# One-column roots ahead of eight norms, and two modulation slices ahead of the first projection

## The chip, the cores and the metric

The kernel runs on one core of a Trainium2 chip. Its engines each work through an instruction queue of their own: TensorE (PE in the profile; PEld is its weight load), VectorE (DVE), ScalarE (ACT), GpSimd (POOL), and SyncE (SP), which here issues nearly all DMA transfers. They meet at semaphores only. The metric is the time of one execution on the device in microseconds (us); lower is better.

## What is computed

The reference is two transformer blocks on a sequence of 256 tokens of 1024 features. The first block mixes tokens in three ways (stick-breaking attention, a convolution, a state-space model), reads a memory by cross-attention and ends in a gated FFN. The second block is modulated by a condition `c`: its scales and shifts come from one product with the large matrix `w_mod`; it mixes with mLSTM and gated linear attention and ends in a PEER layer (16384 experts). What matters for the change are the norms and the modulation:

```python
def rms_norm(x, g):
    y = xf * lax.rsqrt(jnp.mean(xf * xf, axis=-1, keepdims=True) + EPS)
...
h = rms_norm(x, norm_mix_g[l])
p = h @ w_in[l]
...
cond = jax.nn.silu(c)
cond_ctx = jax.nn.silu(c_ctx)
mod = (cond @ w_mod[layer] + b_mod[layer])[:, None, :]
mod_c = cond_ctx @ w_mod[layer] + b_mod[layer]
```

The modulation depends on `c` and `c_ctx` alone, so its products can be made at any time before the second block.

## The kernel before, in words

Activations lie with features on the partitions: `x` and `h` are eight slices of 128 features by 256 tokens. A projection (`project`) is 16 matmuls of 128 x 256 for one 1 MB block of weights (the profile counts two instructions for each f32 matmul).

**Weights.** All weight blocks go through a ring of six slots of 1 MB. TensorE's program asks for them with `weights(name, i)`, which appends to a list `items`; the SyncE program walks that same list and issues the transfers in its order. From the seventh on, each waits until TensorE has released the block that was in its slot six places before. So the order in which TensorE's program names weights is the order of the transfers. Ahead of the list come the parameters `par` and the four parts of `x`; the state-space matrices and the memory `mem` are issued between the first and the second block.

**Norms.** ScalarE squares the slices (`squares_by_pair`), TensorE sums them over the features with a matrix of ones (`part_of_sum`, `whole_sum`), ScalarE takes the root (`std_of`), VectorE the reciprocal, and then VectorE writes the normed slices one by one. `std_of` waits for TensorE's sum (`s.product(key)`) and then issues the root. ScalarE holds one table of functions at a time; the compiler puts an `ACT_TABLE_LOAD` directly ahead of the first instruction that needs another one. Square and Copy need none.

**The start.** TensorE: the sum for the first norm (`mix_sum`); the projections `u`, `conv_b`; the sum for the memory's norm; `conv_a`; small transposes and products for the state-space model (`b_t`, `bu`); the values `v`; the queries and keys `qk`. The products `u`, `conv_b`, `conv_a` need the normed slices of `h` (`h_mix`). VectorE runs the convolution's 62 taps (L1254) behind `conv_a`, and then the state-space scan, at whose end `states_ready` stands.

**The modulation.** `w_mod` has 24 slices (1 MB each; 8 for each of three rows). `mod_items(count)` does the next `count` of them, four matmuls of 32 x 512 each, into banks of PSUM of their own; they are strewn over TensorE's program. The first waits for `cond_ready`, the two Silus of ScalarE (`cond`), which stand behind the memory's norm. The first five slices stand between the norms of the queries and the state-space output `ssm_y`: two, then the second block of the memory's keys (`mem_keys(1)`), then three.

Every product takes the next of four PSUM banks in turn (`begin`) and waits until the engine that reads the bank's former product has taken it.

Of the kernel before, what the change touches and what calls it, by code (L numbers as in the profile page):

```python
# [7 lines left out]
ACT = mybir.ActivationFunctionType  # L8
# [6 lines left out]
P = 128  # L15
# [90 lines left out]
def program(nc, d):  # L106
# [4 lines left out]
    with ExitStack() as ctx:  # L111
        def sb(name, shape, dt=F32):
            t = ctx.enter_context(nc.sbuf_tensor(name, shape, dt))
            return t[tuple(slice(0, n) for n in shape)]

        def sem(name):
            return ctx.enter_context(nc.semaphore(name))
# [3 lines left out]
        par = sb("par", [P, NPAR])  # L121
        ones = sb("ones", [P, P])
        eps = sb("eps", [P, 1])
        mod = sb("mod", [P, 6, KD, 2])
        gain = sb("gain", [P, 3, KD])
        assert COLS["norm2_g"][0] + 6 == T and COLS["normf_g"][0] >= T
# [29 lines left out]
        def cols(name):  # L156
            at, n = COLS[name]
            return par[:, at:at + n]
# [4 lines left out]
        cond = area.take(KD, 32)  # L163
# [135 lines left out]
        def flag(name):  # L299
            if name not in flags:  # L300
                flags[name] = sem(name)
            return flags[name]
# [48 lines left out]
        def _(pe):  # L351
# [6 lines left out]
            def begin(key, *takers, upper=0):  # L358

                before = plan.add(key, takers, upper=upper)  # L360
                if before is not None:
                    after(before)
                return ps[:, plan.bank[key], :]

            def weights(name, i, width=SLOT):

                n = len(items)
                items.append((name, i, width))
                released.append(None)
                open_items.append(n)  # L370
                pe.wait_ge(in_ring[n % RING], 16 * (n // RING + 1))
                return ring[:, n % RING, 0:width]

            def release():
                for n in open_items:
                    released[n] = plan.count
                open_items.clear()

            def mm(out, lhsT, rhs, start=True, stop=True):
                return nc.tensor.matmul(out, lhsT, rhs, start=start, stop=stop, skip_group_check=True)  # L380

            def project(key, takers, name, i, rhs, nk=KD, halves=2, n=T, upper=0):

                bank = begin(key, *takers, upper=upper)
                w = weights(name, i, halves * nk * P).rearrange("p (m k c) -> p m k c", m=halves, k=nk)
                for m in range(halves):
                    for k in range(nk):
                        last = mm(bank[:, m * n:(m + 1) * n], w[:, m, k, :], rhs(k), k == 0, k == nk - 1)
                last.then_inc(made, 1)
                release()  # L390
# [22 lines left out]
            def part_of_sum(bank, key, i):  # L413

                pe.wait_ge(flag(key + "_squares"), i + 1)
                for k in (2 * i, 2 * i + 1):
                    last = mm(bank[:, 0:T], ones, sq[:, k, :], k == 0, k == KD - 1)
                return last

            def whole_sum(bank, key, last):  # L420

                plan.add(key, ("act",))
                assert ps[:, plan.bank[key], :] == bank
                last.then_inc(made, 1)

            def arriving(name):

                seen = [0]

                def rhs(k):  # L430
                    if k == seen[0]:
                        pe.wait_ge(flag(name), k + 1)
                        seen[0] = k + 1
                    return h[:, k, :]

                return rhs
# [12 lines left out]
            def mod_items(count):  # L449

                for n in range(mod_at[0], mod_at[0] + count):
                    r, k = n // KD, n % KD
                    if n == 0:
                        pe.wait_ge(flag("cond_ready"), 1)
                    w = weights("w_mod", n)
                    for j in range(4):
                        last = mm(mod_sum[32 * j:32 * j + 32, r, :], cond[:, k, :], w[:, 512 * j:512 * j + 512],
                                  k == 0, k == KD - 1)
                    plan.add(("mod", n), (), banked=False)
                    last.then_inc(made, 1)  # L460
                    release()
                mod_at[0] += count
# [10 lines left out]
            for i in range(4):  # L473
                last = part_of_sum(bank, "mix_sum", i)
            whole_sum(bank, "mix_sum", last)
            project("u", ("dve",), "w_in", 8, arriving("h_mix"))
            project("conv_b", ("act",), "w_in", 7, hk)
            pe.wait_ge(flag("squares_ready"), 1)
# [31 lines left out]
            def mem_keys(i):  # L510
                project(("xk", i), ("act",), "xa_wk", i, ok)
# [30 lines left out]
            conv_spread()  # L542
            mod_items(2)
            mem_keys(1)
            mod_items(3)
            pe.wait_ge(flag("states_ready"), 1)
            bank = begin("ssm_y", "dve")
            for c in range(NS):
# [196 lines left out]
            for j in range(FB // 2):  # L745
# [3 lines left out]
                for i in range(2):  # L749
                    n = 2 * j + i  # L750
                    pe.wait_ge(flag("hid_split"), n + 1)
                    for m in range(KD):
                        c = slice(m * P, (m + 1) * P)
# [392 lines left out]
        def _(dve):  # L1146
# [402 lines left out]
            def short_conv(dst, src, c):  # L1549
                w0, w1, w2 = (col("conv_w", 8 * j + c) for j in range(3))  # L1550
                link(v.tensor_scalar(dst, src, w1, None, ALU.mult))
                spans = []
                if dst.shape[1] == 2 * T:
                    spans.append((dst[:, 1:T], src[:, 0:T - 1], dst[:, 0:T - 1], src[:, 1:T]))
                    dst, src = dst[:, T:2 * T], src[:, T:2 * T]
                d4, s4 = (t.rearrange("p (r n) -> p r n", n=64) for t in (dst, src))
                spans.append((d4[:, :, 1:], s4[:, :, :-1], d4[:, :, :-1], s4[:, :, 1:]))
                for d1, s1, _, _ in spans:
                    last = v.scalar_tensor_tensor(d1, s1, w0, d1, ALU.mult, ALU.add)
                link(last)  # L1560
                for _, _, d1, s1 in spans:
                    last = v.scalar_tensor_tensor(d1, s1, w2, d1, ALU.mult, ALU.add)
                return last
# [326 lines left out]
        def _(act):  # L1890
            a_ = nc.scalar.activation
            s = Steps(act, "act")

            def squares(dst, src):
                return a_(dst, src, ACT.Square)

            def std_of(key, count, n=T, at=0):

                bank = s.product(key)
                s.took(key, a_(std[:, at, 0:n], bank[:, 0:n], ACT.Sqrt, bias=eps[:, :], scale=1.0 / count))  # L1900

            def copy_out(key, dst, src=None, scale=1.0):
                bank = s.product(key)
                s.took(key, a_(dst, bank if src is None else src(bank), ACT.Copy, scale=scale))  # L1904
# [9 lines left out]
            def squares_by_pair(key, added):  # L1914

                for i in range(4):
                    added(i)
                    pair = slice(2 * i, 2 * i + 2)
                    squares(sq[:, pair, :], x[:, pair, :]).then_inc(flag(key + "_squares"), 1)

            squares_by_pair("mix_sum", lambda i: s.wait(f"x_loaded{i}", 16))
            s.wait("constants_ready", 1)
            std_of("mix_sum", D)
            s.wait("turn_ready")
            for i in (6, 7):
# [15 lines left out]
            bank = s.product("conv_b")  # L1941
            s.took("conv_b", a_(glu_e, halves(bank), ACT.Sigmoid))
            std_of("mem_sum", D, T, 1)
            a_(cond[:, :, 0], cols("c"), ACT.Silu)
            a_(cond[:, :, 1], cols("c_ctx"), ACT.Silu).then_inc(flag("cond_ready"), 1)
            copy_out("b_t", bb_t.rearrange("p i a s -> p (i a s)"))
            for c in range(NS):
                copy_out(("bu", c), bu[:, :, c, :], halves)
# [21 lines left out]
            s.after("ln_mean", "dve")  # L1970
            squares(glu_e, conv).then_inc(flag("conv_squares_ready"), 1)
            std_of("qk_sum", SB_D, 512, 0)
            s.wait("states_ready")
            mem_keys(0)
# [558 lines left out]
```

## Time and profile before

| | us |
|---|---|
| three timed runs | 1684.7, 1689.48, 1689.92 (median 1689.48) |
| the profiled execution | 1686.99 |
| its span, first to last instruction | 1685.3 |
| mean granted TensorE clock | 0.985 of full speed |
| TensorE busy | 1622.6 (96% of the span) |
| VectorE busy | 1082.2 (64%) |
| ScalarE busy | 683.4 (41%) |
| GpSimd busy | 32.5 (2%) |

A row of the timeline gives the start and the length of an instruction (or of a merged run of them), its engine, the line of the kernel, the tile written and the tiles read, and in brackets how long the engine sat idle before it and what ended that. The chain is the work that ended last, followed back from the end of the program. A PE row can merge several products. Granted clock 1.00 is 2.4 GHz, 0.50 is 1.2 GHz.

### The profile page before, as it was taken

The numbers are of one execution on the slowest core, as the hardware profiler recorded it, in microseconds if no ns is written. First come the engines' busy times: TensorE is split into PE (matmuls) and PEld (weight loads), VectorE is DVE, ScalarE is ACT, GpSimd is POOL, SyncE is SP. The second block draws the span as 40 slices with busy tenths as digits, with TensorE's granted clock in tenths as the row PEclk, the third lists the DMA queues.
The fourth block names the chain that finished last, engine by engine and source line by source line (L and its number), as shares of the span: only waits on it lengthen the run. The fifth ranks groups of instructions, "written<-read, shape, count | busy, mean of one in ns | idle before, by whom it ended". The sixth has DMA issues, their size and how long they took to land.

```text
span 1685.3 us, 27871 instructions
## 1 busy us (share of the span) xinstructions
PE 1622.6 (96%) x10342; PEld 1399.5 (83%) x10342; DVE 1082.2 (64%) x1928; ACT 683.4 (41%) x972; POOL 32.5 (2%) x80
## 2 busy tenths in 40 slices
PE   7999898999999999999899999999999999999997
PEld 6676567789999456678899999999999888888885
DVE  6992221346543536736549999898884777777776
ACT  4225112244432233222344565554555444444442
POOL 2002000000000000100000000000000000000000
PEclk9999899999999999999999999999999999999999
DMA  6352934435555222031428887755556777777773
GB/s 259 124 197 100 397 110 179 168 119 186 190 176 170 74 75 100 1 111 40 175 88 230 221 230 225 216 162 160 152 162 209 230 231 230 232 232 232 233 232 109
DMA packets 92382, 293.56 MB, mean 174 GB/s; under 512 B 10256, under 2 KB 43152, under 8 KB 77584
## 3 DMA queue, kind: packets, MB, share of 16 engines
q1 hardware_dynamic: 92160, 292.21, 54.1%
q8 instruction: 55, 0.90, 0.2%
q10 hardware_dynamic: 144, 0.26, 0.0%
q14 instruction: 23, 0.19, 0.0%
HBM read 274.60 MB, written 17.83 MB: 174 GB/s over the span
## 4 chain that ended last, share of the span: by engine, by line
PE 89%; DVE 6%; DMA 3%; ACT 1%; issue 1%; SPq 0%; DVEq 0%; ACTq 0%
PE ps L380 89%; DMA ring<-in_w_mod 1%; DVE big L1254 1%; DVE split_ring L1744 1%; DVE big L1163 1%; DMA ring<-in_peer_u 1%; DVE x L1879 0%; DMA kept_acts<-acts 0%; DVE big L1793 0%; DVE big L1797 0%; DVE big L1795 0%; DVE hh L1464 0%; DMA ring<-in_peer_v 0%; DMA x<-in_x 0%; DVE big L1652 0%
## 5 line engine op out<-in xcount | busy, mean ns | idle before, releaser
L380 PE MATMUL ps<-split_hh,split_ring 128*128 128x256 f32 x3072 | 378.2, 284 | 2.6 <-DVE split_ring L1744 2.3
L380 PEld LDWEIGHTS ps<-split_hh,split_ring 128*128 128x128 f32 x3072 | 370.9, 192 | 3.9 <-DVE split_ring L1744 1.7
L380 PE MATMUL ps<-split_ring 128*128 128x512 f32 (+1 forms) x2048 | 362.5, 340 | 2.6 <-DVE split_ring L1744 2.6
L380 PEld LDWEIGHTS ps<-split_ring 128*128 128x128 f32 x2048 | 313.8, 188 | 51.2 <-DVE split_ring L1744 3.3
L1744 DVE TENSOR_TENSOR split_ring<-ring,split_ring 128x1024 fp32r<-128x1024 f32 x256 | 312.0, 1221 | 48.8 <-ACT split_ring L2239 46.8
L380 PE MATMUL ps<-hh,ring 128*128 128x256 f32 (+1 forms) x816 | 206.8, 414 | 7.9 <-DVE hh L1186 4.3
L2246 ACT ACTIVATE split_ring<-ring 128x1024 fp32r<-128x1024 f32 x128 | 135.9, 1062 | 185.1 <-DMA ring<-in_peer_v 185.1
L380 PEld LDWEIGHTS ps<-hh,ring 128*128 128x128 f32 x816 | 156.1, 192 | 57.2 <-issue 37.7
L2239 ACT ACTIVATE split_ring<-ring 128x1024 fp32r<-128x1024 f32 x128 | 135.3, 1057 | 76.6 <-DMA ring<-in_peer_u 76.4
L380 PE MATMUL ps<-split_ffn_h,split_ffn_w 128*128 128x256 f32 x1056 | 130.3, 287 | 3.5 <-ACT split_ffn_h L2100 3.5
L380 PEld LDWEIGHTS ps<-split_ffn_h,split_ffn_w 128*128 128x128 f32 x1056 | 129.2, 194 | 4.6 <-issue 3.9
L1904 ACT ACTIVATE big<-ps 128x512 f32<-128x512 f32 (+1 forms) x62 | 35.4, 595 | 192.3 <-PE ps L380 169.3
L1853 DVE TENSOR_TENSOR split_ring<-ring,split_ring 128x256 fp32r<-128x256 f32 x128 | 54.4, 425 | 91.0 <-ACT split_ring L2253 90.9
L1435 DVE TENSOR_TENSOR split_ffn_w<-ring,split_ffn_w 128x2048 fp32r<-128x2048 f32 x33 | 75.6, 2291 | 54.7 <-ACT split_ffn_w L2085 54.7
L380 PE MATMUL ps<-ring,hh 128*128 128x512 f32 x224 | 99.5, 601 | 0.8 <-DVE big L1575 0.8
L380 PE MATMUL ps<-big 128*128 128x256 f32 (+12 forms) x656 | 86.8, 325 | 6.2 <-ACT big L1904 4.2
L380 PE MATMUL ps<-big,ring 128*128 128x256 f32 x408 | 91.9, 385 | 0.8 <-DVE big L1423 0.8
L380 PEld LDWEIGHTS ps<-big 128*128 128x128 f32 (+5 forms) x656 | 69.4, 169 | 28.0 <-issue 14.5
L380 PEld LDWEIGHTS ps<-big,ring 128*128 128x128 f32 x408 | 78.4, 193 | 13.4 <-issue 1.4
L380 PEld LDWEIGHTS ps<-ring,hh 128*128 128x128 f32 x224 | 42.5, 193 | 52.2 <-issue 52.0
L1848 DVE TENSOR_TENSOR ring<-ring,big 128x256 f32<-128x256 f32 x128 | 80.4, 628 | 4.2 <-DMA ring<-kept_acts 4.2
L2085 ACT ACTIVATE split_ffn_w<-ring 128x2048 fp32r<-128x2048 f32 x33 | 63.0, 1909 | 32.3 <-PE ps L380 32.3
(296 smaller groups left out, 1615.9 us busy)
## 6 DMA issues: line engine op xcount, KB each, us to landing
ring<-in_peer_u SPq DMA_DIRECT2D x128, 512.0 KB, 4.0
ring<-in_peer_v SPq DMA_DIRECT2D x128, 512.0 KB, 3.7
ring<-in_w_mod SPq DMA_DIRECT2D x24, 1024.0 KB, 5.1
ring<-in_ffn_in SPq DMA_DIRECT2D x22, 1024.0 KB, 4.9
ring<-kept_acts SPq DMA_DIRECT2D x128, 128.0 KB, 3.4
ring<-in_ffn_out SPq DMA_DIRECT2D x11, 1024.0 KB, 4.9
ring<-in_w_out SPq DMA_DIRECT2D x8, 1024.0 KB, 9.3
ring<-in_peer_wq SPq DMA_DIRECT2D x8, 1024.0 KB, 5.9
```

The lines of the kernel that those rows point to most:

```text
L380: return nc.tensor.matmul(out, lhsT, rhs, start=start, stop=stop, skip_group_check=True)
L1163: link(v.reciprocal(r, r))
L1254: ins = v.scalar_tensor_tensor(conv[:, a, :], src, w, conv[:, a, :], ALU.mult, ALU.add)
L1435: v.tensor_tensor(fw_low[:, q, :], ring[:, (ffn_at + n) % RING, :], fw_high[:, q, :].bitcast(F32), ALU.subtract).then_inc(flag("ffn_weight ...
L1744: v.tensor_tensor(low[:, q, :], tile[:, q, :], high[q].bitcast(F32), ALU.subtract)\
L1848: v.tensor_tensor(weighted_[:, q, :], act_in[:, q, :], g_, ALU.mult).then_inc(flag("whole_weighted"), 1)
L1853: v.tensor_tensor(w_low[:, q, :], weighted_[:, q, :], w_high[:, q, :].bitcast(F32), ALU.subtract).then_inc(e_ready, 1)
L1904: s.took(key, a_(dst, bank if src is None else src(bank), ACT.Copy, scale=scale))
L2085: a_(fw_high[:, n % 3, :], ring[:, at % RING, :], ACT.Copy).then_inc(flag("ffn_weights_high"), 1)
L2239: a_(u_high[q], u_tile[:, q, :], ACT.Copy).then_inc(flag("u_high_ready"), 1)
L2246: a_(v_high[q], v_tile[:, q, :], ACT.Copy).then_inc(flag("v_high_ready"), 1)
```

## The change

Three things are done.

1. A function `root_table` issues a root of one column (of the tile `eps` into a tile of its own that nobody reads). `std_of` calls it ahead of its wait for the sum, for eight of its norms: `mix_sum`, `qk_sum`, `ssm_sum`, `xa_sum`, `xq_sum`, `ffn_sum`, `lat_sum`, `peer_sum`.
2. The two Silus that make `cond` move from behind the memory's norm to ahead of the first norm's root.
3. Two of the modulation slices move ahead of the projection `u`; behind `mem_keys(1)` one stands in place of three.

```diff
@@ -121,6 +121,7 @@
         eps = sb("eps", [P, 1])
+        root_of_eps = sb("root_of_eps", [P, 1])[:, :]
         mod = sb("mod", [P, 6, KD, 2])
@@ -473,6 +474,7 @@
             whole_sum(bank, "mix_sum", last)
+            mod_items(2)
             project("u", ("dve",), "w_in", 8, arriving("h_mix"))
@@ -542,7 +544,7 @@
             mod_items(2)
             mem_keys(1)
-            mod_items(3)
+            mod_items(1)
             pe.wait_ge(flag("states_ready"), 1)
@@ -1894,8 +1896,14 @@
+            def root_table():
+
+                a_(root_of_eps, eps[:, :], ACT.Sqrt)
+
             def std_of(key, count, n=T, at=0):
 
+                if key in ("mix_sum", "qk_sum", "ssm_sum", "xa_sum", "xq_sum", "ffn_sum", "lat_sum", "peer_sum"):
+                    root_table()
                 bank = s.product(key)
@@ -1920,6 +1928,8 @@
             s.wait("constants_ready", 1)
+            a_(cond[:, :, 0], cols("c"), ACT.Silu)
+            a_(cond[:, :, 1], cols("c_ctx"), ACT.Silu).then_inc(flag("cond_ready"), 1)
             std_of("mix_sum", D)
@@ -1941,8 +1951,6 @@
             std_of("mem_sum", D, T, 1)
-            a_(cond[:, :, 0], cols("c"), ACT.Silu)
-            a_(cond[:, :, 1], cols("c_ctx"), ACT.Silu).then_inc(flag("cond_ready"), 1)
             copy_out("b_t", bb_t.rearrange("p i a s -> p (i a s)"))
```

In the rows that follow, line numbers of the changed kernel are 1 to 8 higher for the same code. `big` is the arena in which most tiles lie, `hh` holds `h`, `ring` the weights.

SyncE at the start of the program, before: the first transfers, the ring's blocks (L1086) among them.

```order
L1072 DMA par<-in_par 128x266
L1074 DMA x<-in_x 128x512 x4
L1086 DMA ring<-in_w_in 128x2048
L1077 DMA big<-in_ssm_bc 128x512
L1078 DMA hh<-in_mem 128x2048
L1086 DMA ring<-in_w_in 128x2048 x2
L1086 DMA ring<-in_w_in_v 128x2048 x2
L1086 DMA ring<-in_w_in 128x2048
```

The same in the changed kernel.

```order
L1074 DMA par<-in_par 128x266
L1076 DMA x<-in_x 128x512 x4
L1088 DMA ring<-in_w_mod 128x2048
L1079 DMA big<-in_ssm_bc 128x512
L1080 DMA hh<-in_mem 128x2048
L1088 DMA ring<-in_w_mod 128x2048
L1088 DMA ring<-in_w_in 128x2048 x3
L1088 DMA ring<-in_w_in_v 128x2048
L1088 DMA ring<-in_w_in_v 128x2048 [waits product_made]
```

The first two places of the ring belong to modulation slices now, the weights of `u`, `conv_b` and `conv_a` follow in places three to five, and the second block for the values is the seventh, which waits for a slot.

ScalarE around the first norm, before: from the squares (L1895) over the root (L1900) to the sines (L1926).

```order
L1895 ACTIVATE big<-x 128x512 [waits x_loaded3]
L1900 ACT_TABLE_LOAD [waits product_made]
L1900 ACTIVATE big<-ps,eps 128x256 [waits constants_ready]
L1926 ACT_TABLE_LOAD
L1926 ACTIVATE big<-big 128x8 [waits turn_ready]
```

The same in the changed kernel, with the two Silus (L1931, L1932).

```order
L1897 ACTIVATE big<-x 128x512 [waits x_loaded3]
L1931 ACT_TABLE_LOAD
L1931 ACTIVATE big<-par 128x8 [waits constants_ready]
L1932 ACTIVATE big<-par 128x8
L1901 ACT_TABLE_LOAD
L1901 ACTIVATE root_of_eps<-eps 128x1
L1908 ACTIVATE big<-ps,eps 128x256 [waits product_made]
L1936 ACT_TABLE_LOAD
```

The load of the root's table no longer carries the wait for the sum; the Silus and a load of their own stand ahead of it.

TensorE between the sum of the first norm and `conv_b`, before and then after.

```order
L380 MATMUL ps<-big,ones 128x256 [waits mix_sum_squares]
L380 MATMUL ps<-big,ones 128x256
L380 MATMUL ps<-hh,ring 128x256 [waits h_mix,weights_in_slot0]
L380 MATMUL ps<-hh,ring 128x256 [waits h_mix] x7
L380 MATMUL ps<-hh,ring 128x256 x8
L380 MATMUL ps<-hh,ring 128x256 [waits weights_in_slot1]
```

In the changed kernel the slices are the rows of 32 x 512.

```order
L381 MATMUL ps<-big,ones 128x256 [waits mix_sum_squares]
L381 MATMUL ps<-big,ones 128x256
L381 MATMUL ps<-ring,big 32x512 [waits weights_in_slot0,cond_ready]
L381 MATMUL ps<-ring,big 32x512 x3
L381 MATMUL ps<-ring,big 32x512 [waits weights_in_slot1]
L381 MATMUL ps<-ring,big 32x512 x3
L381 MATMUL ps<-hh,ring 128x256 [waits h_mix,weights_in_slot2]
L381 MATMUL ps<-hh,ring 128x256 [waits h_mix] x7
```

`u` stands behind both slices and takes its weights from the third slot; before `ssm_y`, two groups of four such rows are gone in turn.

## Rows read from the trace of the kernel before

**Rows 1.** The page's chain that ended last, shares by engine

```profile
PE 89%; DVE 6%; DMA 3%; ACT 1%; issue 1%; SPq 0%; DVEq 0%; ACTq 0%
```

**Rows 2.** The chain in order of time: start us, us, what (xinstructions)

```profile
15.52 26.11 PE ps L380 x112
...
41.72 0.70 DVE big L1241
...
48.27 23.02 DVE big L1254 x59
...
95.33 72.58 PE ps L380 x413
167.91 8.97 DMA ring<-in_w_mod
...
178.05 15.21 DMA ring<-in_w_mod
```

**Rows 3.** Timeline of the first 40 us, ScalarE and TensorE

```profile
5.89 5.32 PE L380 MATMUL ps<-big,ones 128*128 128x256 f32 x16 [5.89 <-ACT big L1895]
...
6.13 1.92 ACT L1895 ACTIVATE big<-x 128x512 f32<-128x512 f32 x3 [0.39 <-DMA x<-in_x]
...
11.30 1.28 ACT L1900 ACT_TABLE_LOAD   x1 [3.25 <-PE ps L380]
12.59 0.47 ACT L1900 ACTIVATE big<-ps,eps 128x256 f32<-128x256 f32 x1
...
15.52 15.74 PE L380 MATMUL ps<-hh,ring 128*128 128x256 f32 x64 [4.31 <-DVE hh L1186]
...
31.91 1.28 ACT L1900 ACT_TABLE_LOAD   x1
...
36.53 0.22 ACT L1944 ACTIVATE big<-par 128x8 f32<-128x8 f32 x1
36.65 0.20 ACT L1945 ACTIVATE big<-par 128x8 f32<-128x8 f32 x1
```

**Rows 4.** Second and third block: issue (timeline of SP), then KB and us to landing

```profile
4.78 0.65 SPq L1086 DMA_DIRECT2D ring<-in_w_in  x1
...
ring<-in_w_in SPq DMA_DIRECT2D x1, 1024.0 KB, 10.8
...
5.47 0.43 SPq L1086 DMA_DIRECT2D ring<-in_w_in  x1
...
ring<-in_w_in SPq DMA_DIRECT2D x1, 1024.0 KB, 12.5
```

**Rows 5.** Stretches: length, busy PE, PEld, DVE, ACT, POOL, PEclk, DMA share, GB/s

```profile
16.00:19.40 3.40, 3.40 (x9) 2.70 (x9) 3.19 (x13) 3.37 (x6) 0.00 (x0) 0.50 1.01 422
...
193.00:201.00 8.00, 7.70 (x28) 5.35 (x29) 0.00 (x0) 0.00 (x0) 0.00 (x0) 0.57 1.02 424
```

**Rows 6.** Timeline around `ssm_y`: TensorE's slices and `conv_out`, VectorE between

```profile
113.26 2.78 PE L380 MATMUL ps<-ring,big 128*32 128x512 f32 x24
...
117.89 1.00 DVE L1300 SCALAR_TENSOR_TENSOR big<-big,par,ps 128x256 f32<-128x256 f32 x2 [1.14 <-PE ps L380]
118.89 3.34 DVE L1309 SCALAR_TENSOR_TENSOR big<-big,par,ps 128x512 f32<-128x512 f32 x4
...
122.31 0.56 DVE L1323 TENSOR_SCALAR big<-ps 128x384 f32<-128x384 f32 x1
...
123.19 5.45 PE L380 MATMUL ps<-big,ring 128*128 128x256 f32 x24
```

**Rows 7.** Timeline at the norms of `xa` and of the FFN

```profile
240.84 0.47 ACT L1900 ACTIVATE big<-ps,eps 128x256 f32<-128x256 f32 x1 [0.27 <-PE ps L380]
...
343.93 1.28 ACT L1900 ACT_TABLE_LOAD   x1
343.97 1.13 PE L380 MATMUL ps<-big,ones 128*128 128x256 f32 x4 [0.58 <-ACT big L1895]
345.23 0.47 ACT L1900 ACTIVATE big<-ps,eps 128x256 f32<-128x256 f32 x1
```

## The prediction

> **What bounds the kernel now.** Read the page's chain first [rows 1]: 89% of the chain that ended last is TensorE at its matmul helper, so a change can only pay where TensorE stands still or where it is moved. The chain in order of time [rows 2] shows where the two places of this change lie in it. From 15.52 us TensorE works 26.11 us without a break: the products of `u`, `conv_b`, the sum for `mem` and `conv_a`. They end at 41.63, VectorE takes `conv_a` over at 41.72, runs the taps of the convolution (23.02 us from 48.27), and from 95.33 it is TensorE again for 72.58 us, up to the modulation weights that come late (8.97 and 15.21 us of transfer). So any delay of the first projection is handed on, through `conv_a` and the taps, to everything behind. The timeline of the first 40 us [rows 3] shows what sets that first projection today: TensorE's sum of squares ends at 11.21, the table load starts only at 11.30 (its idle time is put down to TensorE), the root at 12.59, and TensorE waited 4.31 us in all, last for the slices of `h` from VectorE. The DMA rows [rows 4] show when weights land, the stretches with the clock [rows 5] how fast TensorE could go there.
>
> **The first norm.** The load of the root's table took 1.28 us, and the root itself began 1.29 us after the load [rows 3], 11.30 to 12.59. Only this one waited: two waits stand in front of that root, and one of them sits on the load. For the norm of `mem` the load ran at 31.91, right behind the sigmoid, while its sum was still being made: where a lone wait stands in front, the load is ahead of it already. In the new order ScalarE ends its squares at 8.05 (6.13 + 1.92), loads Silu's table (1.28, to 9.33), does the two Silus (36.53 to 36.85 in rows 3: 0.32, to 9.65), loads the root's table (to 10.95), does the root of one column, and stands ready near 11.2, when the sum ends at 11.21. The first root starts at 11.3, so `h` comes 1.29 us earlier: its first slice at about 14.2 instead of 15.5, where TensorE could begin.
>
> The 1.28 us of load and 1.29 us from load to root are all that rows 3 show for a change of table. The Trainium skill (ScalarE: Activation LUTs, What ACT_TABLE_LOAD costs) gives 2.66 us for each change, load and drain together; by that figure the two loads now ahead of the first norm would put its root near 13.8, 1.2 us later than before instead of 1.3 earlier. The sum below would not move by it, since `h` would still be there ahead of the weights.
>
> **The weights of the first projection.** The weights go through six ring slots in the order in which TensorE asks for them. Before, `w_in` 8 (for `u`) was the first of them. Now two modulation slices of the same size stand ahead, and `w_in` 8 is the third. Slots are equal, 1024 KB each, and the transfers around them unchanged, so the third slot should land when the third landed before: issued at 5.47, 12.5 us to landing, 17.97. The second slot, now the second modulation slice, was issued at 4.78 and landed 10.8 us later, at 15.58 [rows 4]. So TensorE does the first slice at about 11.3, waits to 15.6 for the second, is done with it by 16.5 or 17.4 (a slice is 0.93 us, 2.78 / 3 in rows 6, or twice that at half clock), waits again, and begins `u` at 18.0 and not at 15.52: **2.5 us later**. The 1.29 us won by the norm are hidden completely behind that transfer. The later weights of this run are needed 7 to 8 us apart (15.74 us for `u` and `conv_b` in rows 3) and land about 2.4 us apart (15.58 to 17.97), so only the first one is late. On SP's queue the second half of the value weights now waits until the first slice is done (about 12.3); it lands far ahead of the value products, which begin only behind `conv_a`.
>
> **The clock of that stretch.** TensorE idled from 11.21 to 15.52, and from 16.0 to 19.4 it was granted 0.50 [rows 5], the lower level, 1.2 GHz. Those 3.4 us did 1.7 us of work; the loss fell on `u` in full. In the new order TensorE is again idle for most of 12.3 to 18.0. I take the same lower grant up to 19.4: `u` then loses (19.4 - 18.0) / 2 = 0.7 instead of 1.7, which gives 1.0 back. First place: 2.5 - 1.0 = **+1.5 us**. The ends: no lower grant under `u` at all (2.5 - 1.7 = +0.8), or one as long as that of 193 to 201 (mean 0.57 over 8 us, so some 6.9 us at half, a loss of 3.4): 2.5 + 1.7 = +4.2.
>
> **The two slices taken out behind.** Ahead of `ssm_y` three slices took 2.78 us [rows 6]; two of them are 1.85. They are on the chain there (the 72.58 us of rows 2), but VectorE is close behind: it waited just 1.14 us for `ssm_y` at 117.89. So that wait shrinks to nothing, and VectorE comes 1.14 earlier, not 1.85. The next meeting is `conv_out`, whose bank comes free with VectorE's first clip, after four copies. Before, TensorE began it at 123.19, behind its scores; now it waits for the clip, which ended at 122.87 and will end at 121.73. That is 123.19 - 121.75 = **-1.45 us**, with -1.1 and -1.85 as the ends. Behind it the two shift together. From the convolution's second weights on, every transfer has the same place in the ring as before, and the late modulation slices start when the value products of `mem` free their slots, so they shift along.
>
> **The other seven roots.** They are put behind the squares and directly ahead of the sum's wait, where the load ran already. Each adds an instruction of one column; the nearest rows are the small activations in rows 3 (0.20 us long, the next one 0.12 after the start of the one before). Where ScalarE waits for the sum anyway this is hidden; the least slack is 0.27 us, at 240.84 [rows 7]. The place where it is not hidden is the norm ahead of the FFN: load from 343.93 to 345.21, TensorE's last part of the sum from 343.97 to 345.10, root at 345.23 and on the chain. The load and the sum end together, so the extra root pushes it: **+0.1 us**, between 0 and +0.2. The load for the rotated angles' sine, which the old place of the Silus spared, lies in ScalarE's wait for the value products: nothing.
>
> **Sum.** +1.5 - 1.45 + 0.1 = about **+0.2 us** on the profiled execution (1686.99, of which the span is 1685.3): 1687.2. The three timed runs lie at 1684.7, 1689.48 and 1689.92, so the profiled one is 2.5 under their median. The middle of all four is 1688.2; with 0.2 that gives **1688.4 us**. No change that can be told.
>
> **Rivals.** *As intended:* the gap is filled, `u` starts as soon as `h` is there (14.2), because its weights land as early as before. Then -1.3 - 1.45 + 0.1 = -2.6, and -4.3 if the clock also stays up (1.7): 1684 to 1685.7. Against it speak the landings in rows 4; for it only that transfers might land more side by side than in turn. *The slices keep the clock up:* TensorE is not idle in one piece any more, so `u` runs at 2.4 GHz throughout: +0.8 - 1.45 + 0.1 = -0.5, some 1687.7. For it speaks that a slice now stands on either side of the wait; against it that from 193 on, where slices alternate with waits for weights, the lower grant came too (0.57 in rows 5). The Trainium skill (TensorE: Matmul & The Clock Gate, What's actually happening) has it that activity releases the throttle, which is this rival's rule. *Slower, the clock stays down:* slices of 32 columns between waits bring the long lower grant of 193 to 201, and `u` with half of `conv_b` run at half speed: +4.2 - 1.45 + 0.1 = +2.8, about 1691. It decides as soon as the lower grant outlasts 19.4 under `u`, each further us of it costing 0.5; for a difference that can be told (0.3%, 5.1 us, about what a measurement of this kernel can tell from no change) the two projections would have to stand at the lower level for more than 11 us.
>
> **How the numbers follow.** My forecast 0.50, the clock kept up 0.20, the clock kept down 0.20, as intended 0.05, something not seen here 0.05. None of the four named cases leaves the 0.3% alone, so faster and slower by over 0.3% come from their ends together with the spread of single runs (5.2 us among the three): 0.07 faster, 0.09 slower, 0.84 within. The range runs from the lowest time shown less 0.9 (near the low end of the sum: +0.8 - 1.85 = -1.1) to the highest with the slower rival's 2.8: 1683.8 to 1692.7.
>
> **What would show it.** Right: the first root of the new profile at about 11.3 with its load ended before; `u` starting near 18.0 with its idle time put down to the transfer of `w_in`; VectorE taking `conv_a` about 1.5 us later than 41.72; at `ssm_y` no wait of VectorE for TensorE, and `conv_out` within 0.3 us of its old time; the root ahead of the FFN 0.1 us further behind its load. Wrong: `u` near 14 us (the weights were there), or TensorE's first run longer than 26.1 us (the clock), or a new wait between 123 and 167 us that eats the slices' 1.45 us.

## The result and the profile after

| | before | after |
|---|---|---|
| median of 22 runs, us | 1687.78 | 1691.08 |
| lowest and highest | 1679.5 to 1691.41 | 1684.2 to 1696.02 |
| the profiled execution | 1686.99 | 1688.32 |
| its span | 1685.3 | 1686.6 |
| granted TensorE clock | 0.985 | 0.984 |

The ratio of the times is 1.0023, with a 95% interval of 1.0012 to 1.0033. The change makes the kernel slower by 0.23%, some 3.9 us of 1687.8 (the medians themselves lie 3.30 us apart). The forecast was no change that can be told, 1688.4 us. It came out as the rival that was called "slower, the clock stays down".

The chain of the profile after has the shares of [rows 1], with TensorE at 89%. New among its lines is `DMA ring<-in_w_in` at 1%, the weights of the first projection.

The chain in order of time, after (start us, us, what; it answers to [rows 2]):

```profile
5.49 13.72 DMA ring<-in_w_in
...
19.26 27.48 PE ps L381 x112
...
46.83 0.70 DVE big L1243
...
100.44 70.86 PE ps L381 x397
171.30 9.13 DMA ring<-in_w_mod
```

Read beside [rows 2], it gives the balance place by place. `u` starts at 19.26 in place of 15.52 (+3.74), and the run up to `conv_a` takes 27.48 in place of 26.11 (+1.37). Together VectorE takes `conv_a` over 5.11 us later (46.83 against 41.72), and the taps and all up to the queries' sum hand these 5.11 on unchanged (100.44 against 95.33). The run that held three slices and now holds one is 1.72 us shorter (70.86 against 72.58). So the late modulation weights are issued 3.39 us later (171.30 against 167.91). At the root ahead of the FFN the shift is 3.83 us (349.06 below, 345.23 in [rows 7]). That this lies close to the 3.9 of the timed runs is in part chance: on the way there the shift was once 4.85 us (228.16 against 223.31 in the chains), and in a second execution it is 2.08 us at the same root (`e8_changed_again` below).

Behind the FFN no instruction was moved or added, apart from the last two of the eight roots, and there the two profiles wander against each other: their spans differ by 1.3 us only. The 22 runs of either kernel lie up to 11.9 us apart, so one pair of executions cannot show 3.9 us at the end. What the places cost is therefore read at the places, and the price of the whole from the medians.

The timeline of the start, after: ScalarE and TensorE, and of VectorE the slices of `h` (start us, us, engine, line, operation, tiles, count, and in brackets the idle time before and what ended it; it answers to [rows 3]).

```profile
5.61 6.72 PE L381 MATMUL ps<-big,ones 128*128 128x256 f32 x16 [5.61 <-ACT big L1897]
...
8.48 0.63 ACT L1897 ACTIVATE big<-x 128x512 f32<-128x512 f32 x1 [1.21 <-DMA x<-in_x]
9.13 1.28 ACT L1931 ACT_TABLE_LOAD   x1
...
10.76 1.28 ACT L1901 ACT_TABLE_LOAD   x1
12.05 0.20 ACT L1901 ACTIVATE root_of_eps<-eps 128x1 f32<-128x1 f32 x1
12.27 1.07 PE L381 MATMUL ps<-ring,big 128*32 128x512 f32 x8
12.37 0.48 ACT L1908 ACTIVATE big<-ps,eps 128x256 f32<-128x256 f32 x1
...
14.67 3.26 DVE L1188 SCALAR_TENSOR_TENSOR hh<-x,par,big 128x256 f32<-128x256 f32 x8
...
16.75 1.06 PE L381 MATMUL ps<-ring,big 128*32 128x512 f32 x8 [3.42 <-DMA ring<-in_w_mod]
19.26 17.10 PE L381 MATMUL ps<-hh,ring 128*128 128x256 f32 x64 [1.44 <-DMA ring<-in_w_in]
```

The load of the root's table no longer waits for the sum, and the root follows the sum at once. But TensorE then waits twice, 3.42 and 1.44 us, and both times a transfer of weights ends the wait, where before it was `h` from VectorE. VectorE writes `h` from 14.67 on, 4.6 us before `u` starts. The clock in these stretches, after (length, busy PE, PEld, DVE, ACT, POOL, then the granted clock, DMA share, GB/s; it answers to [rows 5]):

```profile
13.40:16.70 3.30, 0.00 (x0) 0.00 (x0) 3.27 (x7) 3.29 (x9) 0.00 (x0) 1.00 1.02 427
17.50:18.30 0.80, 0.32 (x4) 0.00 (x0) 0.73 (x5) 0.77 (x2) 0.00 (x0) 1.00 1.03 430
18.30:18.80 0.50, 0.00 (x0) 0.00 (x0) 0.43 (x3) 0.50 (x1) 0.00 (x0) 0.78 1.02 426
19.20:25.40 6.20, 6.14 (x15) 4.89 (x16) 5.96 (x8) 3.49 (x3) 5.62 (x3) 0.50 1.01 419
```

In TensorE's first wait (13.40 to 16.70) the grant is still 1.00, and the second slice runs at it. It falls in the second wait, between 18.30 and 18.80, and the lower level, 0.50 or 1.2 GHz, stays until 25.4, 6.1 us into `u`. Half of these 6.1 us, about 3.1, is lost; measured, it is the 3.03 us between 27.48 and the 24.45 that the same 112 instructions take at 2.4 GHz in experiments below.

### The profile page after: what moved, and what is told of

Same layout as the page of the kernel before. It is cut to its first block, busy times and chain, and to the rows that moved or that the text cites. A ratio compares the mean times of both kernels' runs of the same rounds, so it can differ in the third digit from the quotient of the medians.

```text
span 1686.6 us, 27879 instructions
## 1 busy us (share of the span) xinstructions
PE 1621.8 (96%) x10342; PEld 1398.8 (83%) x10342; DVE 1082.0 (64%) x1928; ACT 686.4 (41%) x981; POOL 32.5 (2%) x80
## 4 chain that ended last, share of the span: by engine, by line
PE 89%; DVE 6%; DMA 3%; ACT 1%; issue 0%; SPq 0%; DVEq 0%; ACTq 0%
PE ps L381 88%; DMA ring<-in_w_mod 1%; DVE big L1256 1%; DMA ring<-in_w_in 1%; DVE split_ring L1746 1%; DMA ring<-in_peer_u 0%; DVE big L1165 0%; DVE x L1881 0%; DVE big L1795 0%; DVE big L1799 0%; DVE big L1797 0%; DVE hh L1466 0%; DMA ring<-in_peer_v 0%; DMA kept_acts<-acts 0%; DVE big L1654 0%
```

## The experiments

Two theories stood against each other for the 5.11 us. By the first, two losses add up: `u`'s weights come third in the queue, and TensorE's idle time brings the lower clock upon `u`. By the second, the eight roots or their loads cost something. The slices taken out ahead of `ssm_y` pay part back by either. In the table, "start" is the start of `u`, "run" its unbroken run on TensorE up to `conv_a`, "`conv_a`" the time at which VectorE takes that over, and "sum" the start of the sum for the queries' norm on TensorE, all from the chains and timelines; the ratio is that of the times against the kernel before, on the same chip.

| kernel | start | run | `conv_a` | sum | ratio (95%) |
|---|---|---|---|---|---|
| before | 15.52 | 26.11 | 41.72 | 95.33 | |
| after | 19.26 | 27.48 | 46.83 | 100.44 | 1.0023 (1.0012 to 1.0033) |
| `e8_changed_again` | 18.57 | 27.43 | 46.09 | 99.71 | 1.0013 (0.9991 to 1.0034) |
| `e1_no_slices` | 15.13 | 26.11 | 41.34 | 94.95 | 1.0001 (0.9981 to 1.0020) |
| `e2_no_roots` | 19.09 | 26.76 | 45.94 | 99.55 | 1.0012 (0.9991 to 1.0034) |
| `e3_one_slice` | 15.76 | 26.12 | 41.98 | 98.01 | 0.9999 (0.9981 to 1.0017) |
| `e4_mem_behind` | 15.03 | 24.45 | 39.58 | 93.19 | 0.9977 (0.9958 to 0.9996) |
| `e5_fill` | 18.52 | 24.45 | 43.07 | 96.69 | 0.9994 (0.9973 to 1.0015) |
| `e6_before_mem_behind` | 16.45 | 26.82 | 43.36 | 96.97 | 0.9995 (0.9978 to 1.0012) |
| `e7_order_one_root` | 15.73 | 24.45 | 40.27 | 93.88 | 0.9986 (0.9970 to 1.0002) |

**The slices put back.** The changed kernel with its roots and Silus as they are, and all slices at their old place.

```diff
-            mod_items(2)
             project("u", ("dve",), "w_in", 8, arriving("h_mix"))
...
             mem_keys(1)
-            mod_items(1)
+            mod_items(3)
```

> The changed kernel with its roots and its early Silus, but the modulation slices back in their old place (none ahead of u, three behind mem_keys(1)); w_in 8 is the first block of the ring again. Theory (the loss is the place of the weights: u's block lands third, and the clock stays down for it): u starts at 14.2 to 15.2 us, conv_a is taken at or before 41.7, the FFN's root comes 0.2 us later, the whole is 0 to 2 us under the kernel before. Rival (the roots and the early Silus cost the time): as the changed kernel, 3 us and more above before.

The first projection is where it was before the change, in start and length, and so is the time (1686.57 us against 1686.93). The chain of this kernel:

```profile
15.13 26.11 PE ps L381 x112
```

Everything that the change costs hangs on the slices; roots and Silus alone, with the load out of TensorE's way, neither cost nor gain what can be measured. In this execution `u` comes 0.39 us earlier, although the last part of `x` landed late (its last squares start at 8.55) and ScalarE with its two loads had the root only at 12.22; what the early load brings when `x` is on time, this run does not show.

**The roots taken out.** The changed kernel, slices ahead of `u`, without the roots of one column.

```diff
             def std_of(key, count, n=T, at=0):
 
-                if key in ("mix_sum", "qk_sum", "ssm_sum", "xa_sum", "xq_sum", "ffn_sum", "lat_sum", "peer_sum"):
-                    root_table()
                 bank = s.product(key)
```

> The changed kernel without its eight roots of one column; Silus and slices stay moved. Theory: as the changed kernel less the 0.2 us of the FFN's norm, so 3 us above before; the load of the first root's table still runs ahead of its wait, since only one wait stands in front of it. Rival (the roots cost the time): as before, within 1 us.

The time decides nothing (1686.79 us against 1686.93, an interval with 1 in it). The trace does: the loss at the first projection is there in nearly full size without any root. Its timeline shows more, first ScalarE at the first norm, then at the FFN's:

```profile
10.64 1.28 ACT L1906 ACT_TABLE_LOAD   x1
11.93 0.47 ACT L1906 ACTIVATE big<-ps,eps 128x256 f32<-128x256 f32 x1
...
344.35 0.63 ACT L1897 ACTIVATE big<-x 128x512 f32<-128x512 f32 x1 [7.14 <-DVE x L1374]
345.00 1.28 ACT L1906 ACT_TABLE_LOAD   x1
346.29 0.47 ACT L1906 ACTIVATE big<-ps,eps 128x256 f32<-128x256 f32 x1
```

The load runs ahead of the sum without a root too. The Silus carry the wait for the constants now, so only the sum's wait is left in front of the root, and the load stands ahead of it, as before the change at the norms of `mem` (31.91 in [rows 3]) and of the FFN [rows 7]. The roots do nothing that the moved Silus had not already done.

**One slice in place of two.** One slice ahead of `u`, so that its weights come second.

```diff
-            mod_items(2)
+            mod_items(1)
             project("u", ("dve",), "w_in", 8, arriving("h_mix"))
...
             mem_keys(1)
-            mod_items(1)
+            mod_items(2)
```

> The changed kernel with one slice ahead of u in place of two (and two behind mem_keys(1)). w_in 8 is now the second block. Theory: it lands at 15.6 to 16.7 us, u starts there, 0.1 to 1.2 us behind the kernel before; the slice gives 0.9 us back at ssm_y; the whole within 1 us of before unless the clock stays down longer than 3.4 us. Rival (any slice in front wakes or spares the clock, the order of transfers matters little): half of the changed kernel's loss, 1.5 to 2 us.

`u` starts 0.24 us behind the kernel before and runs as long as there. So one place further back in the queue costs next to nothing against before, but it also takes back what the earlier norm had won: here the root started at 10.99 and VectorE wrote `h` from 13.28 on, while the second block lands at about 15.6 [rows 4]. The trace puts TensorE's wait of 3.80 us down to VectorE, whose first slices had been written by then; but the weights, issued at 4.61, landed 11.1 us later, at 15.71, and `u` starts at 15.74, so it is they that ended it:

```profile
ring<-in_w_in SPq DMA_DIRECT2D x1, 1024.0 KB, 11.1
```

The gain of the slice left out behind (72.58 to 72.19) did not show at the end of this execution, because the lower clock fell on the queries and keys, whose run took 24.29 us where it takes 21.86 in the others. That run in the chain of this kernel, and its clock (columns as above):

```profile
72.33 24.29 PE ps L381 x100
```

```profile
72.30:76.00 3.70, 3.67 (x9) 2.96 (x10) 3.67 (x2) 0.00 (x0) 0.00 (x0) 0.50 0.02 9
```

Whether the one slice brought that on or chance did was not tried; the timed runs lie at the time before (1685.98 against 1686.93).

**The weights brought forward.** The changed kernel whole; the transfers of `mem` and the state-space matrices (1.25 MB) stand behind the third block of weights on SyncE's queue, and not behind the first.

```diff
             for n, (name, i, width) in enumerate(items):
-                if n == 1:
+                if n == 3:
                     sp.dma_start(ssb, d["ssm_bc"]).then_inc(flag("ssm_bc_loaded"), 16)
                     sp.dma_start(other, d["mem"]).then_inc(flag("mem_loaded"), 16)
```

> The changed kernel with only its transfers reordered: the state-space matrices and mem (1.25 MB together) are issued behind the third block of the ring and not behind the first; both slices stay ahead of u. Theory: the third block lands 3 us earlier, at 15 to 16.2 us, u starts there, and with the slices' 1.7 us won at ssm_y the whole is 3 to 4.5 us under the changed kernel, at or somewhat under before. Rival (the loss comes from TensorE's order or from the clock by itself): as the changed kernel.

This is the answer for the first loss, and more: 1683.25 us against 1686.93, faster than the kernel before. Its chain, its timeline on TensorE and its clock:

```profile
4.09 10.89 DMA ring<-in_w_in
...
15.03 24.45 PE ps L381 x112
...
93.19 70.86 PE ps L381 x397
```

```profile
11.78 1.92 PE L381 MATMUL ps<-ring,big 128*32 128x512 f32 x16
15.03 1.35 PE L381 MATMUL ps<-hh,ring 128*128 128x256 f32 x5 [1.33 <-DMA ring<-in_w_in]
```

```profile
15.00:20.00 5.00, 4.97 (x23) 4.40 (x24) 4.66 (x18) 4.97 (x8) 0.80 (x1) 1.00 1.02 424
```

The two slices run back to back, TensorE waits once for 1.33 us, `u` starts 4.2 us earlier than in the changed kernel and runs at 1.00 throughout. The sum of the queries' norm comes 2.14 us before the old time (93.19 against 95.33) in place of 5.11 behind it. Nothing is held up by the later `mem`: the sum for its norm lies inside the unbroken 24.45 us, and the run behind takes the changed kernel's 70.86.

**The gap filled.** The changed kernel with its late weights, and matmuls of a matrix of ones with itself in TensorE's two waits. Nobody reads what they make.

```diff
-            mod_items(2)
+            mod_items(1)
+            fill(14)
+            mod_items(1)
+            fill(5)
             project("u", ("dve",), "w_in", 8, arriving("h_mix"))
```

Each `fill` is so many times `mm(ps[:, 7, 0:P], ones, ones)`, 128 x 128 x 128.

> The changed kernel with matmuls that nothing reads put into TensorE's two waits for weights (14 of 128 x 128 behind the first modulation slice, 5 behind the second), so that it does not idle there; the order of transfers is the changed kernel's. Theory (two separate losses: the place of u's weights, and the lower clock that the idle time brings): u still starts at 18 to 19.2 us, but the run of 112 rows from u to conv_a takes 24.4 to 24.6 us and not 27.5, and the whole is some 3 us under the changed kernel, near before. Rival (the transfer alone is the loss, the clock has its own course): the run stays at 26 to 27.5 us and the time at the changed kernel's.

This separates the second loss from the first. TensorE at the start, then the clock, in this kernel:

```profile
11.26 1.06 PE L381 MATMUL ps<-ring,big 128*32 128x512 f32 x8
12.26 3.39 PE L381 MATMUL ps<-ones 128*128 128x128 f32 x28
16.04 1.06 PE L381 MATMUL ps<-ring,big 128*32 128x512 f32 x8 [0.39 <-DMA ring<-in_w_mod]
17.04 1.38 PE L381 MATMUL ps<-ones 128*128 128x128 f32 x10
18.52 1.78 PE L381 MATMUL ps<-hh,ring 128*128 128x256 f32 x7
```

```profile
18.50:26.00 7.50, 7.48 (x35) 6.60 (x36) 7.23 (x9) 3.24 (x3) 7.09 (x4) 1.00 1.01 417
```

`u` starts at 18.52, within 0.05 us of the unaltered changed kernel's second profiled execution (18.57, same chip), so its weights are as late; but its run takes 24.45 us and not 27.43. The 3 us of the run are the clock's alone. The time lies with the kernel before (1684.28 us against 1686.24; the interval holds 1).

**The kernel before, with the same transfers behind.** The edit of `e4_mem_behind` in the kernel before.

```diff
             for n, (name, i, width) in enumerate(items):
-                if n == 1:
+                if n == 3:
                     sp.dma_start(ssb, d["ssm_bc"]).then_inc(flag("ssm_bc_loaded"), 16)
                     sp.dma_start(other, d["mem"]).then_inc(flag("mem_loaded"), 16)
```

> The kernel before with only its transfers reordered as in the run e4_mem_behind (state-space matrices and mem behind the ring's third block). Theory: u is bound by h here and not by its weights, so u starts at 15.5 to 16 us as before, the run from u to conv_a stays at 26.1 us, and the time at before's within 1 us. Rival (the other order alone is what made e4_mem_behind fast): 2 us and more under before.

1684.93 us against 1686.24, no difference that can be told. Here `u` waits for `h`, not for weights, so weights that are there earlier give nothing, and TensorE's wait and the lower clock stay: the run is 26.82 us. In this execution TensorE's sum took 6.25 us in place of 5.32 [rows 3], and root and `u` (16.45) came about a microsecond later with it. The lower grant here came ahead of `u`, and it lasted about as long as in the changed kernel, though no slice stands at the start:

```profile
14.50:21.00 6.50, 4.55 (x11) 3.70 (x12) 6.16 (x19) 6.46 (x13) 0.16 (x1) 0.50 1.03 429
```

By the traces the gain of `e4_mem_behind` is therefore one of the changed kernel's slices together with the order of transfers, not of the order alone; the intervals of the two times overlap.

**The order, with one root.** `e4_mem_behind` without the eight roots, and a single one at the FFN, ahead of the last squares of the norm, so that the load runs before the last part of the sum is asked for.

```diff
             def std_of(key, count, n=T, at=0):
 
-                if key in ("mix_sum", "qk_sum", "ssm_sum", "xa_sum", "xq_sum", "ffn_sum", "lat_sum", "peer_sum"):
-                    root_table()
                 bank = s.product(key)
...
                 if i < 3:
                     ffn_high(i)
+                else:
+                    root_table()
                 s.after(("xa_out", i), "dve")
```

> The kernel of e4_mem_behind without the eight roots, and with a single root of one column ahead of the last squares of the FFN's norm, where ScalarE waits for x anyway. Theory: start as in e4_mem_behind (u at 15 us, run of 24.5 us), the FFN's root directly behind TensorE's sum, 0.2 us less between the last squares and it; the whole 3.5 to 4.5 us under before. Rival (the roots of one column carry part of e4_mem_behind's gain): back at before.

1683.42 us against 1686.24, an interval that just reaches 1 (0.9970 to 1.0002). The first projection is at full clock again (24.45), although here the slices do not run back to back; the second slice and `u` on TensorE, in this kernel:

```profile
13.22 1.06 PE L381 MATMUL ps<-ring,big 128*32 128x512 f32 x8 [0.67 <-DMA ring<-in_w_mod]
15.73 1.13 PE L381 MATMUL ps<-hh,ring 128*128 128x256 f32 x4 [1.44 <-DMA ring<-in_w_in]
```

ScalarE at the FFN's norm, in this kernel:

```profile
337.27 0.63 ACT L1897 ACTIVATE big<-x 128x512 f32<-128x512 f32 x1 [5.62 <-DVE x L1374]
339.12 0.47 ACT L1906 ACTIVATE big<-ps,eps 128x256 f32<-128x256 f32 x1 [1.22 <-PE ps L381]
```

The load is gone from between the last squares and the root: 1.85 us from the one to the other, where the changed kernel took 2.06 and the kernel before 1.95. That is all a load taken away brings there, 0.1 us, because the sum is ready almost as late.

**The changed kernel once more**, beside the last three on their chip, with no edit.

> The changed kernel itself once more, on the same chip as the three others, for a second look at its landings. Theory: u's block lands at 17.9 to 19.3 us (in a profile where the last part of x lands early, at 7.4, near 18; where it lands late, at 8.5, near 19.2), the run from u to conv_a takes 25.5 to 27.5 us, the time is 3 to 4 us above before. Rival (the landing of 19.2 was an accident, and the loss with it): u at 18.0, run of 25 us, the time within 1 us of before.

Again the late weights, and the lower clock on `u` in its chain and its windows:

```profile
5.42 13.11 DMA ring<-in_w_in
...
18.57 27.43 PE ps L381 x112
```

```profile
18.55:24.00 5.45, 5.43 (x13) 4.36 (x14) 5.21 (x8) 3.78 (x3) 4.59 (x3) 0.50 1.01 418
```

Its median is that of the kernel before on this chip (1686.24 us both); the interval, 0.9991 to 1.0034, is compatible with the 1.0023 of the 22 runs and with no difference; twelve runs don't resolve it. The first projection is 4.37 us later than in the kernel before (46.09 against 41.72). At the FFN's root 2.08 us of that are left (345.23 in [rows 7]):

```profile
347.31 0.46 ACT L1908 ACTIVATE big<-ps,eps 128x256 f32<-128x256 f32 x1
```

## Why the prediction was wrong

The forecast was +1.5 for the first projection, -1.45 for the slices taken out and +0.1 for the FFN's root, +0.2 in all. The traces show +5.11, -1.72 and +0.1; what remains at the FFN is +3.83. In the second execution (`e8_changed_again`) the first term is +4.37, and +2.08 remains at the FFN. Two of three terms hold. The first one failed, in both of its parts: of the 3.6 us by which it was off, 1.2 lie in the landing (+3.74 for +2.5) and 2.4 in the clock (+1.37 for -1.0), which failed in its sign.

**The first norm: right.** The load no longer waits, the root follows the sum, and what is won is hidden behind the weights. In the profiled execution the root starts at 12.37 and not at 11.3: the last part of `x` landed later (its last squares start at 8.48), which kept ScalarE until about 12.2, and TensorE's sum, 16 instructions that took 5.32 us in [rows 3], took 6.72 and ended at 12.33. The order of events is the one described. Not so the prediction's "only this one waited": before the change another load of the root's table, at 781.13, also waits for TensorE (3.33 us), and it waits as long after; TensorE works without a break there, so it costs nothing. The moved Silus do it, not the root of one column (`e2_no_roots`). The Trainium skill (ScalarE: Activation LUTs, What ACT_TABLE_LOAD costs) gives 2.66 us for a change of table; an estimate from it, with two changes behind the last squares (8.48 + 0.63), puts the root behind 14.4. It stood at 12.37, so the measured 1.29 us from a load to the next instruction decide.

**The landing: right in kind, 0.6 to 1.3 us short.** `u` was to start at 18.0 and did at 19.26, at 18.57 in the second execution. The step took the third block's landing from a single row, 5.47 + 12.5 [rows 4]. The same block, issued at 5.42 to 5.49, took 12.99, 13.11 and 13.72 us in three executions, and 13.90 in a fourth, issued at 5.15. That `e1_no_slices` and `e4_mem_behind` bring `u` to 15.1 shows that the place of the weights in the queue is what delays it.

**The clock: the step that failed.** The working said: the same lower grant up to 19.4; `u`, starting later, has less of it under itself, and 1.0 us comes back. That fixed the end of the lower stretch to a time of the old trace. But the stretch belongs to the idle time ahead of it, not to a time of day. The idle time moved, and the lower grant moved with it and lasted longer: from between 18.30 and 18.80 to 25.40, against 16.00 to 19.40 in [rows 5]; in the second execution it is 0.50 from before 18.55 to past 24. In place of -1.0 the clock cost +1.37. The upper end that the same step gave, a loss of 3.4 us from the stretch at 193 to 201, was nearly the truth (27.48 - 24.45 = 3.03). But that slices between waits make the stretch long is not shown: in `e6_before_mem_behind`, with no slice at the start, it lasted as long, from 14.5 to 21.3, and cost 2.37 us (26.82 - 24.45). What the long stretches at the start have in common stands in the last section.

`e5_fill` shows the cause by taking only the idle time away, at the same landing. The rule of the Trainium skill (TensorE: Matmul & The Clock Gate, What's actually happening) is that activity releases the throttle. The rows agree, the grant rose again 6.1 us into `u`, but the rival built on that rule, "the slices keep the clock up", is excluded as the change stands: two slices of 1.06 us, 3.42 us of idle time between them and 1.44 behind, left `u` at 0.50. The clock stayed up where the waits were short, with the slices back to back (1.33 us behind them in `e4_mem_behind`) or apart (0.67 us between and 1.44 behind in `e7_order_one_root`).

**The slices behind: right, 0.27 us more.** VectorE does not wait for `ssm_y` any more, as said. After, the timeline of TensorE's last slice, VectorE behind it and `conv_out` (it answers to [rows 6]):

```profile
118.37 1.06 PE L381 MATMUL ps<-ring,big 128*32 128x512 f32 x8
...
121.76 0.99 DVE L1302 SCALAR_TENSOR_TENSOR big<-big,par,ps 128x256 f32<-128x256 f32 x2
122.67 2.94 DVE L1311 SCALAR_TENSOR_TENSOR big<-big,par,ps 128x512 f32<-128x512 f32 x4
125.70 0.56 DVE L1325 TENSOR_SCALAR big<-ps 128x384 f32<-128x384 f32 x1
...
126.58 1.78 PE L381 MATMUL ps<-big,ring 128*128 128x256 f32 x7
```

Counted from the queries' sum, L1302 comes 1.24 us earlier (121.76 - 100.44 = 21.32, before 117.89 - 95.33 = 22.56), and from there to the first clip VectorE takes 3.94 us in place of 4.42; the four copies (L1311 here, L1309 before) account for most of that with 2.94 in place of 3.34. Together 1.72, and TensorE follows at the same distance of 0.88 us.

**The roots: right.** The only one on the path is the FFN's. After:

```profile
347.00 0.63 ACT L1897 ACTIVATE big<-x 128x512 f32<-128x512 f32 x1 [7.14 <-DVE x L1374]
347.65 1.28 ACT L1901 ACT_TABLE_LOAD   x1
348.95 0.20 ACT L1901 ACTIVATE root_of_eps<-eps 128x1 f32<-128x1 f32 x1
349.06 0.46 ACT L1908 ACTIVATE big<-ps,eps 128x256 f32<-128x256 f32 x1
```

From the last squares to the root it is 2.06 us, 1.94 without the root of one column (`e2_no_roots`): +0.1, as said. In the timed runs such a difference can't be seen.

**The rivals.** "As intended" is excluded: `u`'s weights came 4.6 us behind the first slices of `h`. "Slower, the clock stays down" is what happened: +2.8 was its price, and +3.83 stands at the FFN in this execution, mostly because the first projection lost 5.11 and not 4.2. It had a chance of 0.20, against 0.50 for the forecast. The predicted range held the time, and so did the bound of 0.3%, but the forecast's sign for the clock was wrong.

What stays open: why the first transfers land up to a microsecond earlier or later from one execution to the next, what decides whether the lower grant lasts 3.4 or 6.8 us, which places the lower grant takes behind the FFN in a single execution, and whether the lower clock on the queries in `e3_one_slice` has to do with its slice.

## What to carry to other kernels

Work put into a wait must be fed by what has already landed: each block of weights put ahead of another in a queue moves that one back (here by some 2.5 us from the second place to the third), so bring the transfers that nobody needs yet behind both (against the kernel before, 1.0023 became 0.9977, and 0.9986 in a second kernel of that order, there with an interval that reaches 1). And what a stretch at the lower clock costs is not bound to its old time: it moves with the work behind the idle time, so price it at the new place, by the longest stretch that the trace shows, and shorten or fill the idle time ahead of it. Before adding an instruction to place a load, look at which waits stand in front of it; moving another instruction that takes one of the two waits did the same here.

## What the runs showed of the hardware

- The lower grant came late. In the changed kernel TensorE stood idle for 3.42 us at 1.00, ran a slice at 1.00, and fell to 0.50 in the next wait, of 1.44 us. In the kernel before it stood idle for 4.3 us at 1.00, as the row below of its own windows shows, and fell half a microsecond into `u` [rows 5]. With matmuls that nobody needs in the waits (3.39 and 1.38 us of them) it stayed at 1.00.

```profile
11.20:15.50 4.30, 0.01 (x1) 0.01 (x1) 2.37 (x3) 4.16 (x8) 0.00 (x0) 1.00 1.01 427
```

- The 112 instructions of the first projection take 24.45 us in three different kernels, to the hundredth. The longer runs, from 26.11 to 27.48 us, each had a stretch at the lower level under them, so the length of such a run tells the clock as plainly as the windows do.

- In seven of the ten profiled executions TensorE stood idle for 3.09 to 4.31 us at a stretch between the first norm's sum and `u`, and in all seven the lower grant came; in `e4_mem_behind`, `e5_fill` and `e7_order_one_root`, where no such stretch was longer than 1.44 us, it stayed at 1.00. The lower grant lasted 3.4 us where it came with `u` already running (the kernel before, `e1_no_slices`, `e3_one_slice`), and 6.8 us where TensorE still had idle time before it when it came (the changed kernel twice, `e2_no_roots`, `e6_before_mem_behind`). No run was made to test whether that decides the length.
